# Hybrid decoder block on eight cores: reordered prologue loads and fills, and two kinds of work moved at the hand-over from projections to scan

### What is the reference?

```python
h = rms_norm(x, norm_w)
p = h @ w_in
(qa, ka, va, za, qi, ki, wi, qb, kb, vb, zb, bb, ab, ga, gb) = split_columns(p)
ya = sparse_attention(qa, ka, va, qi, ki, wi, rel_bias, q_norm_w, k_norm_w)   # top-256 keys by the indexer
ya = (ya * silu(za)) @ w_proj_a
q, k, v = split(silu(causal_depthwise_conv(concat([qb, kb, vb]), conv_w)))
o_b = gated_delta_rule(l2_norm(q), l2_norm(k), v, g, beta)                    # q, k: (B, T, 8, 128)
yb = (rms_norm(o_b, gdn_norm_w) * silu(zb)) @ w_proj_b
return x + (sigmoid(ga) * ya + sigmoid(gb) * yb) @ w_out
```

### Which lines change?

In the prologue the 1 MB load of own chunk 0 (the indexer queries qi 0 and qi 1) is issued ahead of token tiles 5 to 8, where the first weight load stood, and the first weight load comes behind them; TensorE computes qi 0 and qi 1 behind the transposes of tiles 5 and 6 and starts the first span of the small features behind those of tile 7. In the projections' loads the group "second" is issued one slot later, behind weight load 24 and the last own loads, and the group "first" two slots later. The SiLU and the square of the delta-rule queries stand on ScalarE ahead of the last projection bank instead of behind it, and the square is kept in `raw_q` instead of in `band`. The norm of the attention queries is cut in two, with its second half behind the own queries' logarithms; each attention key tile is normed beside its own exponential instead of one group later; and the transposes of the attention's gate stand behind the last two mixes.

```diff
--- before.py
+++ after.py
@@ -199,10 +199,10 @@
         sp.dma_start(nw_rows[:], norm_w.rearrange("l (k p) -> (l k) p", p=P)).then_inc(nw_loaded, 16)
         for j in range(2, 5):
             load(j)
-        weights.load_feature(sp, 0)
+        weights.load_own(sp, 0)
         for j in range(5, NT):
             load(j)
-        weights.load_own(sp, 0)
+        weights.load_feature(sp, 0)
         sp.dma_start(consts[:, P:], const_tab[:, P:]).then_inc(normed.consts, 16)
         weights.load_own(sp, 1)
         weights.load_feature(sp, 1)
@@ -250,13 +250,12 @@
                         nc.scalar.activation(h_own[:, 4 * (m % 2):4 * (m % 2) + 4, HALO:], src,
                                              ACT.Copy).then_inc(own_ready, 1)
                     nc.scalar.activation(h_high[at], src, ACT.Copy).then_inc(high_ready, 1)
-            if t == 4:
+            if t == 6:
                 act.wait_ge(weights.loaded[0], 32)
                 raw_w, high, _ = weights.split_of(0)
                 nc.scalar.activation(high, raw_w, ACT.Copy).then_inc(weights.high_ready, 1)
-            if t == 8:
-                early_fills.scalar(act, 0)
-        early_fills.scalar(act, 1)
+            if t in (7, 8):
+                early_fills.scalar(act, t - 7)
         early_fills.scalar(act, 2)
 
     def on_vector(dve):
@@ -302,7 +301,7 @@
                 invert(t + 1)
             if t + 2 < NT:
                 average(t + 2)
-            if t == 5:
+            if t == 7:
                 dve.wait_ge(weights.high_ready, 1)
                 raw_w, high, low = weights.split_of(0)
                 nc.vector.tensor_tensor(low, raw_w, high, ALU.subtract).then_inc(weights.low_ready, 1)
@@ -324,10 +323,10 @@
                     last = nc.tensor.transpose(tr[(2 * t + g) % 4][:, k, 0:n], xn[:n, t % 2, f:f + P],
                                                ident[:n, :n])
                 last.then_inc(turned, 1)
-            if t == 6:
-                early_fills.tensor(pe, 0)
-        early_fills.tensor(pe, 1)
-        early_fills.tensor(pe, 2)
+            if t in (5, 6):
+                early_fills.tensor(pe, t - 5)
+            if t == 7:
+                early_fills.tensor(pe, 2)
     return Programs(on_sync, on_gpsimd, on_tensor, on_scalar, on_vector)
 
 
@@ -349,7 +348,7 @@
         self.slots = len(self.features)
         self.late = self.own[-LATE_OWN:]
         self.in_slots = len(self.own) - LATE_OWN
-        fills = [("small", 0), ("qi", 0), ("qi", 1), ("small", 1), ("qi", 2), ("qi", 3), ("small", 2), ("cw",), ("small_turned",)]
+        fills = [("qi", 0), ("qi", 1), ("small", 0), ("small", 1), ("qi", 2), ("qi", 3), ("small", 2), ("cw",), ("small_turned",)]
         rel = [("rel", 2 * p + i, s) for p in range(H // 2) for s in range(len(spans(T))) for i in range(2)]
         self.own_of = {}
         at = 2
@@ -393,7 +392,8 @@
         self.plan = plan
         self.stage = [sem(f"saved{i}") for i in range(plan.STAGES)]
         self.y = [sem(f"y_saved{i}") for i in range(plan.Y)]
-        self.x, self.inverse, self.step, self.qb_conved = (sem(n) for n in ("x_saved", "inverse_ready", "step", "qb_conved"))
+        self.x, self.inverse, self.step, self.qb_conved, self.yq_step = (
+            sem(n) for n in ("x_saved", "inverse_ready", "step", "qb_conved", "yq_step"))
         self.filled, self.read_act, self.read_dve = (sem(n) for n in ("filled", "read_act", "read_dve"))
 
     def wait_outputs(self, eng, what):
@@ -528,7 +528,7 @@
     grown, own_masked, masked = (sem(n) for n in ("grown", "own_masked", "masked"))
     decay_act, decay_dve, scored, solved, lanes_ready = (
         sem(n) for n in ("decay_act", "decay_dve", "scored", "solved", "lanes_ready"))
-    step, qb_conved, first_tap = saves.step, saves.qb_conved, sem("first_tap")
+    step, qb_conved, yq_step, first_tap = saves.step, saves.qb_conved, saves.yq_step, sem("first_tap")
     picked_out, summed, logged, u_weighed = (sem(n) for n in ("picked_out", "summed", "logged", "u_weighed"))
 
     def read(eng, key):
@@ -585,9 +585,8 @@
             if n == 4:
                 read(sp, ("decay",))
                 loads.tables(sp)
-            if n == plan.slots - 4:
+            if n == plan.slots - 3:
                 loads.second(sp)
-            if n == plan.slots - 3:
                 loads.new(sp)
             if n == plan.slots - 2:
                 loads.last(sp, save_inverse, load_own)
@@ -606,6 +605,7 @@
                 for b in range(NB):
                     src = dram["U"].rearrange("t h j i -> (t h) j i")[:, BLK * b:BLK * b + BLK, BLK * b:BLK * b + BLK]
                     sp.dma_start(lanes[:, b], src).then_inc(lanes_loaded, 16)
+            if n == H + KA + 2:
                 loads.first(sp)
 
     def save_inverse(sp):
@@ -850,9 +850,17 @@
                 last = nc.scalar.activation(grow[:, h % E, t], grow[:, h % E, t], ACT.Exp, bias=neg_gsum[:, t, h:h + 1])
             last.then_inc(grown, 1)
 
+        def gate_queries():
+            act.wait_ge(qb_conved, CONV)
+            nc.scalar.activation(yq[:], yq[:], ACT.Silu).then_inc(yq_step, 1)
+            act.wait_ge(yq_step, 1)
+            nc.scalar.activation(raw_q[:, :, 0:P], yq[:], ACT.Square).then_inc(yq_step, 1)
+
         act.wait_ge(zeroed, 3)
         for key in fills[EARLY_FILLS:]:
             what = key[0]
+            if key == fills[-1]:
+                gate_queries()
             if what in plan.BY_DVE:
                 if what == "decay":
                     decay_end()
@@ -1074,17 +1082,16 @@
             delta += [both("SKV", 0 <= before < LAST, before) + ([("vt", t)] if 2 <= t < LAST else [])]
         delta += [([("Y6", ahead)] if ahead else []) + ([("W6", t)] if now and t else [])]
     S = range(len(spans(T)))
-    head = [[("gate_queries",), ("q_norm",)], [("own", 0)], both("qs", True, "own") + [("own_queries",)]] + [[("vtr", 0, g)] for g in range(3)] + [[("turn_x", 0), ("own", 1)]]
-    head += [[("row",), ("vtr", 1, 0)], [("vtr", 1, 1)], [("ksq", 0), ("vtr", 1, 2)], [("qT",), ("own", 2), ("ksq", 1)]]
+    head = [[("q_square",)], [("own", 0)], both("qs", True, "own") + [("q_norm",)]] + [[("vtr", 0, g)] for g in range(3)] + [[("turn_x", 0), ("own", 1)]]
+    head += [[("own_queries",), ("row",), ("vtr", 1, 0)], [("vtr", 1, 1)], [("ksq", 0), ("vtr", 1, 2)], [("qT",), ("own", 2), ("ksq", 1)]]
     for f in range(2):
         head += [[("vtr", 2 + f, 0)], [("ksum", f, 0), ("vtr", 2 + f, 1)], [("ksum", f, 1), ("vtr", 2 + f, 2)],
                  [("ksum", f, 2), ("ksq", f + 2)]]
     head += [[("ksum", 2, 0), ("ksum", 2, 1)], [("ksum", 2, 2), ("own", 3)]] + [[("ksum", 3, s)] for s in S]
-    head += [[("kexp", f), ("band", f)] + ([("knorm", f - 1)] if f else []) for f in range(KA)]
+    head += [[("kexp", f), ("knorm", f), ("band", f)] for f in range(KA)]
     pair = lambda what, p, *rest: [(what, 2 * p + i, *rest) for i in range(2)]
     for p in range(PAIRS + 1):
         if p < PAIRS:
-            head += [[("knorm", KA - 1)]] if p == 1 else []
             head += [pair("logit", p, c) for c in range(len(key_chunks()))]
         if p >= 2:
             head += [[("mix", p - 2, half)] for half in range(2)]
@@ -1092,7 +1099,7 @@
             head += [pair("turnp", p - 1, g) for g in range(3)]
         if p < PAIRS:
             head += [pair("exp", p)]
-    head += [[("gate",), ("gturn",)], [("mix", PAIRS - 1, 0)], [("mix", PAIRS - 1, 1)], [("gated",)]]
+    head += [[("gate",), ("mix", PAIRS - 1, 0)], [("mix", PAIRS - 1, 1)], [("gturn",)], [("gated",)]]
 
     plan, at, early, steps = [], 0, 3, len(delta) - 6
     for i, group in enumerate(delta):
@@ -1108,7 +1115,7 @@
 JOBS_BY_DVE = ("row", "vtr", "qT", "Y5", "Z", "ZT", "at", "logit", "band", "ya")
 
 
-def branches(nc, keep, place, tables, banks, saves, consts, decay, own_decay, yq, hidden, qa, gdn_norm_w, rel_bias, table, q_norm_w, k_norm_w, dram, gT, oT, last_w, weights, h_own):
+def branches(nc, keep, place, tables, banks, saves, consts, decay, own_decay, yq, hidden, qa, gdn_norm_w, rel_bias, table, q_norm_w, k_norm_w, dram, gT, oT, last_w, weights, h_own, raw_q):
 
 
 
@@ -1133,7 +1140,7 @@
     eps, qT, flip = (place[n] for n in ("eps2", "qT", "flip"))
     kT, va, band, probT, logs, vraw = (last_w.place[n] for n in ("kT", "va", "band", "probT", "logs", "vraw"))
     k_square = probT.rearrange("p s t i -> p s (t i)")
-    q_square = band[:, 4:8].rearrange("p a (b i) -> p (a b) i", i=P)
+    q_square = raw_q[:, :, 0:P]
     logit, LOGITS = logs, KA
     values_in = [vraw[:, 0], vraw[:, 1], logs[:, 2], vraw[:, 0]]
     band_rev = vraw.rearrange("p s t -> p (s t)")[:, 0:H * 2 * P].rearrange("p (h j) -> p h j", h=H)
@@ -1154,8 +1161,9 @@
     v_turned, v_scaled, q_normed_own = sem("v_turned"), sem("v_scaled"), sem("q_normed_own")
     x_turned, ks_made, rhs_made, vn_made, v_new, skv_made, s_kept = (sem(n) for n in (
         "x_turned", "ks_made", "rhs_made", "vn_made", "v_new", "skv_made", "s_kept"))
```

(42 more changed lines are left out.)

### What did one profiled run look like?

One profiled execution on the slowest core, in us unless ns is written; L12 is line 12 of the kernel. 1 busy time (PEld: TensorE's weight loads), 2 busy tenths in 40 slices (PEclk: granted clock), 3 DMA queues, 4 the chain that ended last, 5 costly groups with the idle time before them and its releaser, 6 DMA issues.

```text
span 627.0 us, 11086 instructions; the slowest of 8 cores (614.8 to 627.0 us)
## 1 busy us (share of the span) xinstructions
PE 585.8 (93%) x4387; PEld 525.4 (84%) x4387; DVE 438.2 (70%) x684; ACT 293.8 (47%) x626; POOL 176.1 (28%) x118
## 2 busy tenths in 40 slices
PE   3698999999999999999999996988999899999997
PEld 2597899999999999999999995975777678888643
DVE  3922459988986799988999999605647767754510
ACT  6636544666866751123322431157556465573600
POOL 1872209533432222222334334100205411111000
PEclk9999999999999999999999997999999989997999
DMA  7955019556758555893552179784887525581950
GB/s 185 304 130 146 7 52 296 192 131 189 256 127 281 148 156 120 206 247 114 147 147 72 47 243 246 200 226 157 200 180 159 110 52 112 106 276 39 318 214 33
DMA packets 153862, 103.03 MB, mean 164 GB/s; under 512 B 62308, under 2 KB 142396, under 8 KB 153740
## 3 DMA queue, kind: packets, MB, share of 16 engines
q1 hardware_dynamic: 136548, 82.04, 50.3%
q10 hardware_dynamic: 17264, 20.29, 9.4%
HBM read 80.04 MB, written 22.00 MB: 163 GB/s over the span
## 4 chain that ended last, share of the span: by engine, by line
PE 78%; issue 5%; DMA 5%; ACT 5%; POOL 3%; DVE 2%; SPq 1%; ACTq 0%; DVEq 0%; POOLq 0%
PE bank L98 15%; PE bank L100 14%; PE bank L99 14%; PE bank L107 12%; PE bank L1986 4%; PE bank L729 3%; DMA own_raw<-in_w_in 3%; PE bank L1473 2%; PE bank L1480 2%; PE bank L1560 2%; DMA xt<-in_x_hist 2%; POOL branch_space L1338 2%; PE bank L715 1%; PE bank L1545 1%; PE bank L1460 1%
## 5 line engine op out<-in xcount | busy, mean ns | idle before, releaser
L98 PE MATMUL bank<-h_high,w_high 128*128 128x352 f32 (+3 forms) x600 | 196.7, 328 | 0.0
L100 PE MATMUL bank<-h_high,w_low 128*128 128x352 f32 (+3 forms) x600 | 193.0, 322 | 0.0
L99 PE MATMUL bank<-h_low,w_high 128*128 128x352 f32 (+3 forms) x600 | 192.8, 321 | 0.0
L98 PEld LDWEIGHTS bank<-h_high,w_high 128*128 128x128 f32 (+1 forms) x600 | 112.6, 188 | 1.5 <-ACT early_free L784 1.0
L99 PEld LDWEIGHTS bank<-h_low,w_high 128*128 128x128 f32 (+1 forms) x600 | 112.7, 188 | 0.5
L100 PEld LDWEIGHTS bank<-h_high,w_low 128*128 128x128 f32 (+1 forms) x600 | 112.4, 187 | 0.2
L945 DVE SCALAR_TENSOR_TENSOR early_free<-early_free,cw 128x1040 f32<-128x1040 f32 x48 | 87.4, 1820 | 11.1 <-ACT early_free L822 10.0
L784 ACT ACTIVATE early_free<-bank 128x352 f32<-128x352 f32 (+3 forms) x77 | 32.5, 450 | 113.0 <-PE bank L100 98.7
L622 POOL CAST w_high<-w_raw 128x1024 fp32r<-128x1024 f32 x24 | 26.6, 1110 | 175.9 <-PE bank L100 170.1
L107 PE MATMUL bank<-own_raw,h_own 128*128 128x256 f32 x256 | 60.2, 390 | 6.8 <-DMA own_raw<-in_w_in 5.1
L624 POOL TENSOR_TENSOR w_low<-w_raw,w_high 128x1024 fp32r<-128x1024 f32 x24 | 62.1, 2589 | 2.0
(11 more groups left out here) (233 smaller groups left out, 939.8 us busy)
## 6 DMA issues: line engine op xcount, KB each, us to landing
own_raw<-in_w_in SPq DMA_DIRECT2D x22, 1024.0 KB, 12.0
w_raw<-in_w_in SPq DMA_DIRECT2D x24, 512.0 KB, 9.8
y_dram<-early_free ACTq DMA_DIRECT2D x16, 576.0 KB, 4.4
early_free<-grow_dram SPq DMA_DIRECT2D x8, 576.0 KB, 6.9
U_dram<-early_free ACTq DMA_DIRECT2D x8, 576.0 KB, 4.5
branch_space<-y_dram SPq DMA_DIRECT2D x9, 512.0 KB, 5.6
branch_space<-y_dram SPq DMA_DIRECT2D x36, 128.0 KB, 5.2
xt<-in_x_hist SPq DMA_DIRECT2D x8, 512.0 KB, 7.9
```

The source lines that it names most:

```text
L98: nc.tensor.matmul(out, w_high, x_high, start=(k == 0), stop=False)
L99: nc.tensor.matmul(out, w_high, x_low, start=False, stop=False)
L100: last = nc.tensor.matmul(out, w_low, x_high, start=False, stop=(k == len(ws) - 1))
```

### How fast was the old version?

| | us |
|---|---|
| time, median of 3 runs | 631.97 (631.88 to 633.22) |
| the profiled execution, its own time | 628.93 |
| its slowest core (core 1), span | 627.0 |
| spans of its eight cores | 614.8 to 627.0 |
| core 1: TensorE matmul busy | 585.8 (93%) |
| core 1: VectorE busy | 438.2 (70%) |
| core 1: ScalarE busy | 293.8 (47%) |
| core 1: GpSimd busy | 176.1 (28%) |

### What was predicted before the run?

The prediction took the kernel as bound by TensorE's stream, 93% busy. Its terms, 5.5 + 4 + 2 + 1 = 12.5 us off 632, gave 619.5, set to 620.5 us for part given back, between 615 and 627.

### Did it help?

Faster: a run takes 3.3% less time than it did.

The changed kernel takes 610.72 us (median; 631.92 for the kernel before beside it), a ratio of 0.9668 with a 95% interval of 0.9617 to 0.9719. That is 21 us less, where 11.5 us less had been forecast. So core 1 gained 21.4 us between the two profiled executions, while the slowest core, another one after than before, gained 18.4. One execution of 656.56 us, with one die at a granted clock of 0.88 to 0.93, is left out of the ratio.

The account below looks back on a forecast made before the run.

Parts of the forecast that it names:

- Step 1: End of the projections: issuing "second" behind the last weight and own loads removes a wait and slow matmuls; 5.5 us.
- Step 2: Hand-over: ScalarE's SiLU and square (2.4 us) and the late logarithms (1.7 us) stop holding TensorE; 4 us.
- Step 3: Scan: earlier key norms and a later gate transpose take the 2.3 us wait and a little more; 2 us.
- The rival: Scan, key norms put back: low clock had another cause, so waits return at clock 1.00; 612 to 614.5 us, no chance given.
- Step 4: Prologue: 3.7 us of query matmuls move into gaps, less token tiles about 2 us later; 1 us.
- What was to be given back: Scan: its loads don't all come earlier with TensorE, so part of the gain returns; 619.5 becomes 620.5 us.
- The strongest way to the other side: Late token tiles and a weight split delay every fill 4 us or more, scan absorbs gains; 634 us, slower 0.03.

### Why the prediction missed: most waits were found, the key norms and the scan's clock were not priced

The prediction named the direction and the four places, and it put the time at 620.5 us, 615 to 627; it was 610.72 us.

**The main cause of the measured 21 us.** Waits on TensorE's stream went in three parts of the kernel: the projections, the hand-over behind them up to the fourth late own chunk, and the scan up to the attention's output projection. In the projections and the scan TensorE's clock had also been granted at 1.2 GHz behind those waits. On the core that had been the slowest, the projections became 7.4 us shorter, the hand-over 5.4 us and the scan 8.6 us. Put back one at a time, the early wait in the load queue cost 6.1 and 7.3 us on two cores, the order at the hand-over 5.5 us, the key norms' order 5.5 us and the gate's transposes 1.6 us. Over half of the gain is idle time: on this core a wait of 5.1 us for a load went, the listed waits of the hand-over (those over 0.15 us) fell from 6.2 to 2.9 us, and those of the scan from 7.8 to 3.9, 12.3 us together. Most of the rest is matmuls that no longer run at half the clock, 2.3 us in the projections and 4.7 in the scan. These are gains of one core. The slowest core of the profiled executions went from 627.0 to 608.6 us, 18.4 us, as it was another one after the change.

**Step 1, the load queue: right in mechanism, sized too low.** The queue of SyncE stood still for 31 us in front of a load that needed a saved y, with the last weight and own loads behind it. The prediction read 5.1 us of wait and 2.1 us of slow matmuls on the slowest core, and then cut the 7.2 us to 5.5 because other cores had waited only 1.7 to 3.6 us. That reading was wrong: two of them waited 5.1 and 5.0 us. Measured: 7.4 us on the slowest core, 2.0 to 7.6 over the eight, and the cores came out within 0.8 us of each other (354.2 to 355.0 us for the projections, from 356.5 to 362.4). The core that is the slowest after the change, core 2, gained 7.3 us here, so the discount was wrong for the cores that set the time.

**Step 2, the hand-over: nearly right.** Forecast 4 us, the sum of two waits; measured 5.4 us, the same on every core. On the slowest core the listed waits fell by 3.3 us, with a clock at 1.2 GHz for about 3 us around the first wait. But the low clock is not what was missing in the sum. On core 4 of the kernel before the clock stayed at 1.00 there, and the stretch took the same 44.8 us:

```profile
PE bank L1527 <- ACT branch_space L1765: 1.2, 1, 1.2
```
```profile
412.00:420.00 8.00, 3.16 (x13) 1.65 (x13) 1.53 (x4) 7.51 (x11) 0.00 (x0) 1.00 0.81 279
```

There TensorE waited 1.2 us more for ScalarE where on the slowest core slower matmuls filled the time. ScalarE was busy 7.5 of these 8 us, and its chain set the length. With this third wait the sum would have been 5.4 us.

**Step 3, the scan: the step that failed.** The prediction gave 2 us: the 2.3 us wait of the gate's transposes "and a little more", in which the earlier key norms were counted at next to nothing. The scan gave 8.6 us, and the key norms' order alone is worth 5.5 us. The waits' list of the kernel before held the evidence in pieces, three lines of 1.0 to 1.6 us, which the prediction passed over:

```profile
PE bank L1538 <- DVE branch_rest L1722: 1.6, 1, 1.6
PE bank L1545 <- DVE branch_rest L1722: 1.1, 1, 1.1
...
PE bank L1450 <- issue: 1.0, 1, 1.0
```

They are one event. The timelines of VectorE and of GpSimd in the kernel before, at the place:

```profile
497.84 0.58 DVE L1722 CUSTOM_DVE_ANT_0 branch_space<-bank,score 128x400 f32<-128x400 f32 x1 [3.87 <-POOL branch_space L1338]
```
```profile
493.57 1.90 POOL L1334 TENSOR_TENSOR branch_space<-branch_space,norm_k 128x1024 f32<-128x1024 f32 x1 [6.39 <-DVE branch_space L1610]
495.43 2.38 POOL L1338 TENSOR_TENSOR branch_space<-branch_space 128x1040 f32<-128x1040 f32 x1
```

The last key norm (L1338) ran on GpSimd behind the scaling of a value tile (L1334), although GpSimd had been idle for 6.4 us ahead of that: in its own order the scaling came first and waited for VectorE. The masked maximum waited 3.9 us for the norm, TensorE's banks for the maximum, 1.6, 1.0 and 1.1 us, and from 500 to 508 us TensorE ran at a granted clock of 0.57. In the changed kernel the norms were done earlier and one wait of 0.8 us is left there, with the clock at 1.00. With the key norms' old order put back alone, both returned: 1.6, 1.0 and 1.0 us of waits, and a granted clock of 0.57. The scan of the core looked at took 7.2 us more, of which 1.7 is a wait for a load of X, a saved tensor that the scan reads back. It stands 33 us ahead of the norm's waits, and most cores of the changed kernel have it too. The rival, that the clock had fallen for some other reason (the late own load, the hand-over), is out, since both of those were in their changed form in that run.

For the gate's transposes the clock was less certain. With their old order put back alone their wait was 1.8 us and the clock fell behind it on three cores of eight; on a core where it didn't, this part was worth 1.6 us in the scan. In the kernel before it fell there on six of eight cores.

What the clock cost in the scan can be read by comparing cores. The scan less its listed waits is 114.0 to 114.2 us on all five cores of the changed kernel whose clock stayed at 1.00, and longer on the others (us, first chip):

| kernel, core | scan | listed waits | time at 1.2 GHz, about | scan less waits |
|---|---|---|---|---|
| after, core 0 | 116.9 | 2.9 | 0 | 114.0 |
| after, core 4 | 119.0 | 4.9 | 0 | 114.1 |
| after, core 3 | 121.3 | 4.5 | 7 | 116.8 |
| after, core 2 | 122.7 | 4.4 | 10 | 118.3 |
| before, core 7 | 123.7 | 7.9 | 7 | 115.8 |
| before, core 1 | 126.7 | 7.8 | 14 | 118.9 |

TensorE has the same matmuls in both kernels, so on the slowest core before the low clock cost about 4.8 us in the scan, behind the key norms' waits and the gate's. The prediction had no term for it.

**Step 4, the prologue: right in kind, too small to size.** Forecast 1 us: 3.7 us of query matmuls moved into gaps, less token tiles that come about 2 us later. On the core that was the slowest before, the fifth set of transposes waited 2.9 us for its token tile and started at 22.4 us instead of 19.5, the queries' matmuls ran beyond the gap, and the first key fill started at 52.9 us in both kernels. In the mean of the eight cores it started 0.6 us earlier. With the old prologue put back it started 1.5 us later in the mean of eight cores, and the time of the program was the same within 0.05%.

**What was to be given back.** The prediction held back 1 us for loads of the scan that don't come earlier with TensorE. That wait is there, for X, and it grew: before, two cores of eight had it, with 0.9 and 1.1 us; after, seven have it, with 0.9 to 1.9 us, and another of up to 1.0 us close behind it. On three of them the clock fell there, on core 2 for about 10 us. It is the only low stretch ahead of that core's end, it cost 4.2 us by the table above, and it makes core 2 the slowest. Core 4 waited longer and kept its clock. The stretches of core 2 and of core 4 after:

```profile
453.00:460.00 7.00, 6.04 (x52) 4.64 (x47) 3.99 (x11) 2.62 (x9) 0.00 (x0) 0.61 0.76 147
```
```profile
PE bank L1458 <- DMA branch_space<-X_dram: 1.9, 1, 1.9
```
```profile
453.00:461.00 8.00, 7.04 (x87) 5.53 (x86) 5.89 (x19) 5.91 (x13) 0.32 (x1) 1.00 0.83 163
```

The strongest way to the other side was that late token tiles delay every fill by 4 us and the scan takes the rest up. The fills were not delayed. With the early wait in the load queue put back, the projections ended 6 to 7 us later on two cores, and the scan on them was 118.5 and 118.9 us, within the 116.9 to 122.7 of the changed kernel. Whether a microsecond or two comes back through a shorter wait for X is not shown.

The Trainium skill ("TensorE: Matmul & The Clock Gate", section "What's actually happening") says that the clock is set by how busy TensorE has been recently. By that the trace agrees in kind, with 0.57 from 500 to 508 us behind the waits before and 1.00 over the same work after. Its section "Terms" puts the penalty of such time at the time at the lower clock times its missing share, an estimate of 3.5 us for 7 us at 1.2 GHz. Measured were 1.7 and 2.7 us in the scans of the table, and none in the hand-over, where TensorE would have waited for ScalarE anyway. The measured costs decide: all of them are below the page's.

What stays open: why equal waits are followed by a low clock on one core and not on another. The four parts put back add up to 19.9 us in their stretches, near the 21.4 us of the one core, but they come from another chip, and in two of them a wait for X was taken off. That the group "first" was moved by two slots as well was not tried by itself, though it bears on when the scan's loads come.

### What carries over to other kernels?

Price a wait on TensorE with the granted clock of the stretch behind it: list the stretches of low clock beside the waits first, and read several small waits within 10 us as one event with one cause. Then compare cores of one execution that differ in the clock, since a low clock costs nothing where TensorE would have waited anyway. Follow that cause through the in-order programs of the other engines, since an engine that is 28% busy can still hold the critical result behind an instruction that waits. In a queue that issues all loads, put a load whose wait comes late behind the loads that are needed sooner. Read each wait on all cores, and size the gain by the cores near the slowest, before and after.

### What did the runs show of the hardware that was not expected?

Waits far shorter than the late own load's were followed by a low clock: 1.6, 1.0 and 1.1 us within 5 us by 0.57 over 8 us (on one core of eight for about half as long), and 1.4 and 1.0 us on core 2 after by 0.61 over 7 us, while 0.9 and 1.0 us on core 1 and even 1.9 and 1.0 us on core 4, at the same place, were followed by none. Behind the gate's transposes a wait of 2.3 us in the kernel before was followed by a low clock on six cores of eight, one of 1.8 us on three of eight. Two other chips ran the kernel before in 640 and 648 us instead of 632 us, with the same program on every core, and the ratio of the changed kernel to it was nearly the same on the third chip (0.969) as on the first (0.967). In the traces of those two chips every core has stretches at a granted clock of 0.81, up to 43 us long, of which the first chip's traces have none.
